# Reading GpSimd's token-number registers without range assertions

**Profile.** How to read it: one execution, slowest core, us unless ns; L and a number is a source line. 1 busy time by engine, 2 the same in 40 slices (tenths; PEclk the granted TensorE clock), 3 DMA queues, 4 the chain that set the end, 5 groups by cost and what they waited for, 6 DMA issues and landing times.

```text
span 1614.0 us, 29603 instructions
## 1 busy us (share of the span) xinstructions
PE 1506.6 (93%) x8022; PEld 702.8 (44%) x8023; DVE 512.5 (32%) x1106; ACT 299.6 (19%) x492; POOL 389.4 (24%) x2384
## 2 busy tenths in 40 slices
PE   7999999999999978999898999989999989999898
PEld 5677776676576522323233332323233323333233
DVE  4665323134652432222222222222222222222233
ACT  3224222122410201111111111111111111111123
POOL 1321202012103013333333332323333333323220
PEclk9999999999999998999999999999999999999999
DMA  5234221216584667999969999969999978999961
GB/s 181 105 116 132 93 72 59 98 57 210 180 260 150 280 279 314 429 429 428 429 282 430 428 429 428 428 277 430 428 428 429 428 333 373 428 429 428 428 240 33
DMA packets 72036, 477.65 MB, mean 296 GB/s; under 512 B 7531, under 2 KB 18340, under 8 KB 47332
## 3 DMA queue, kind: packets, MB, share of 16 engines
q1 hardware_dynamic: 68982, 466.99, 70.9%
q0 software_dynamic: 2480, 8.98, 2.0%
q10 hardware_dynamic: 528, 1.05, 0.2%
HBM read 470.12 MB, written 6.62 MB: 295 GB/s over the span
## 4 chain that ended last, share of the span: by engine, by line
PE 34%; POOLq 29%; issue 18%; POOL 14%; DVE 3%; DMA 1%; ACT 1%; DVEq 0%; ACTq 0%
PE ps L660 33%; POOLq L647 28%; POOL arena L650 14%; POOLq L650 1%; DMA arena<-in_w_in 1%; DVE arena L1649 1%; DMA arena<-in_state_delta 1%; DVE arena L1804 0%; DVE arena L1646 0%; PE ps L739 0%; DVE arena L1711 0%; DMA arena<-in_x_prompt 0%; PE ps L853 0%; DVE arena L1650 0%; PE ps L793 0%
## 5 line engine op out<-in xcount | busy, mean ns | idle before, releaser
L660 PE MATMUL ps<-arena 128*64 128x512 f32 (+11 forms) x7678 | 1460.8, 466 | 90.5 <-DVE arena L1945 79.8
L660 PEld LDWEIGHTS ps<-arena 128*64 128x64 f32 (+7 forms) x7678 | 659.9, 145 | 880.9 <-issue 698.0
L650 POOL COPY arena<-arena 128x8 f32 x2240 | 297.4, 197 | 723.2 <-issue 723.2
L1939 DVE COPY arena<-arena 128x512 f32<-128x512 f32 x35 | 14.9, 427 | 341.0 <-POOL arena L650 341.0
L1931 DVE TENSOR_SCALAR arena<-ps 128x512 f32<-128x512 f32 x35 | 24.2, 692 | 309.7 <-PE ps L660 309.7
L1442 ACT ACTIVATE arena<-ps,arena 128x512 bf16<-128x512 f32 x35 | 24.1, 688 | 363.0 <-DVE arena L1947 363.0
L1437 ACT ACTIVATE arena<-arena 128x512 f32<-128x512 f32 x35 | 22.1, 632 | 348.1 <-DVE arena L1931 348.1
L1437 ACT ACT_TABLE_LOAD x35 | 44.9, 1283 | 10.3 <-DVEq L1909 9.7
L1439 ACT ACTIVATE arena<-ps 128x512 f32<-128x512 f32 x35 | 20.9, 598 | 104.3 <-PE ps L1119 104.3
L1533 DVE SCALAR_TENSOR_TENSOR arena<-arena 128x344 f32<-128x344 f32 x48 | 35.5, 740 | 1.7
L1950 DVE SCALAR_TENSOR_TENSOR arena<-ps,arena 128x512 f32<-128x512 f32 x35 | 26.3, 752 | 26.5 <-ACT arena L1442 26.5
(11 more groups left out here) (287 smaller groups left out, 646.8 us busy)
## 6 DMA issues: line engine op xcount, KB each, us to landing
arena<-in_moe_w SPq DMA_DIRECT2D x192, 2048.0 KB, 15.1
arena<-in_w_in SPq DMA_DIRECT2D x15, 2048.0 KB, 10.8
arena<-in_state_delta POOLq DMA_DIRECT2D x16, 512.0 KB, 6.4
arena<-in_w_proj_a SPq DMA_DIRECT2D x2, 2048.0 KB, 11.3
out_sd_s<-arena SPq DMA_DIRECT2D x8, 512.0 KB, 5.7
arena<-in_w_proj_b SPq DMA_DIRECT2D x2, 2048.0 KB, 11.3
arena<-in_w_out SPq DMA_DIRECT2D x2, 2048.0 KB, 7.9
arena<-in_ple_gate_w SPq DMA_DIRECT2D x2, 2048.0 KB, 23.6
```

What stands on the lines that cost most here:

```text
L650: m = pool.tensor_copy(xg[:, :, s0 + i:s0 + i + 1], h2T[:, :, bass.ds(token, 1)])
L660: return pe.matmul(out, lhsT, rhs, start=first, stop=last, skip_group_check=True)
```

**Timings so far.**

| what | value |
|---|---|
| median of three runs | 1621.0 us (1616.48 to 1621.02) |
| profiled execution, time and span | 1615.82 us, 1614.0 us |
| busy PE, PEld, DVE, ACT, POOL | 93%, 44%, 32%, 19%, 24% of the span |
| chain that ended last | PE 34%, POOLq 29%, issue 18%, POOL 14% |
| of it L660 (matmul), L647, L650 | 33%, 28%, 14% (and POOLq L650 1%) |
| mean granted TensorE clock | 0.977 |
| HBM over the span | 470.12 MB read, 295 GB/s in all |

**Task.**

```python
def moe_ffn(h, router_w, router_b, w1, b1, w2, b2):
    ...
    logits = h.astype(jnp.float32) @ router_w.astype(jnp.float32) + router_b.astype(jnp.float32)
    top_vals, top_idx = lax.top_k(logits, TOP_K)
    gates = jax.nn.softmax(top_vals, axis=-1).astype(h.dtype)
    ...
    xb = h_pad[row_tok].reshape(n_blocks, MOE_BLOCK, d)

    def expert_block(args):
        xe, e = args
        hid = xe @ w1[e] + b1[e]
        gate = jnp.minimum(hid[:, :D_EXPERT], SWIGLU_LIMIT)
        up = jnp.clip(hid[:, D_EXPERT:], -SWIGLU_LIMIT, SWIGLU_LIMIT)
        act = gate * jax.nn.sigmoid(SWIGLU_ALPHA * gate) * (up + 1.0)
        return act @ w2[e] + b2[e]

    yb = lax.map(expert_block, (xb, block_e)).reshape(rows, d) * row_gate[:, None]
    return jnp.zeros((n + 1, d), h.dtype).at[row_tok].add(yb)[:n]
```

**Modification.** The call that loads 32 token numbers into GpSimd's registers declared the range 0 to TOK - 1 and had it checked at run time. It still declares the range; the run-time check is left out. The copies, their order and all semaphores are as before.

```diff
                 for s0 in range(0, SLOTS, 32):
                     _, tokens = nc.values_load_multi_w_load_instructions(token_list[0:1, s0:s0 + 32], engines=[pool.engine],
-                                                                         min_val=0, max_val=TOK - 1)
+                                                                         min_val=0, max_val=TOK - 1,
+                                                                         skip_runtime_bounds_check_because=
+                                                                         "each is the number of at most one token, or zero")
                     for i, token in enumerate(tokens):
                         m = pool.tensor_copy(xg[:, :, s0 + i:s0 + i + 1], h2T[:, :, bass.ds(token, 1)])
```

**Forecast.** GpSimd was taken to pace the loop before, and weight loads at 429 GB/s to limit it after. 12 us at double blocks plus some 4 us at the end gave 16 us, 1619 to 1603 us, range 1588 to 1614.

**After the run.** Run time went down by 1.3%.

| | before | after |
|---|---|---|
| median of six runs each | 1618.59 us (1616.14 to 1621.02) | 1598.99 us (1592.04 to 1600.39) |
| ratio, 95% interval | | 0.9866 (0.9846 to 0.9887) |
| span of the profiled execution | 1614.0 us | 1590.2 us |
| instructions in the trace | 29603 | 25123 |

The change makes the kernel faster. The medians lie 19.6 us apart; the ratio, which is estimated apart from them, makes it 1.3%, about 22 us. The execution that was profiled after the change is the fastest of its six (1592.04 us), so the two profiles lie further apart, 23.8 us.

The account below looks back on a forecast made before the run.

Parts of the forecast that it names:

- GpSimd set the pace before: Loop over 35 expert blocks: GpSimd takes 27.69 us a block, evenly, and TensorE waits for it, 2.3 us a block.
- The check leaves altogether, and GpSimd with it the path: GpSimd's gather: assertion and register operation go for 64 tokens, at least 10.6 us a block; its block falls to 17 us or less.
- Weights at 429 GB/s, 29.3 us an expert, are the next limit: Expert weight loads: 12.58 MB an expert at 429 GB/s take 29.3 us, longer than a block, so they cap the gain.
- TensorE alone at 25.4 us a block: TensorE in the expert loop: without its waits a block would need 27.69 - 2.3 = 25.4 us.
- the 78 us that can't be had: Expert loop: 34 x 2.3 = 78 us if TensorE alone set the pace; mostly unavailable, as weights arrive no faster.
- 12 us regained at the three double blocks: Three experts with two blocks for one load: DMA stalls fall from 42 us to 30 us in all, 12 us gained.
- 10 us of stall for each: Each double block after the change: rest of the first block's down projection, then one unit of the second, 10 us.
- 4 us at the end: Last block of the loop: it follows its load more closely, gaining some 4 us.
- The start, left out: First block of the loop: the prediction has no term for it; gains are counted only at double blocks and the end.

**Why the prediction came out right, and which of its terms missed.**

The main cause: before the change, GpSimd's gather of 64 rows took 27.69 us a block and set the pace of the expert loop. 14.5 us of it were the range checks, which run on GpSimd's sequencer one token at a time (0.227 us each, an operation of 147 ns, an assertion of 18 ns and the gaps between). Without them the gather takes 12.7 us and is off the path, and the loop runs at the rate at which expert weights arrive. That rate caps the gain: of the 20.6 us that the loop and what follows it got shorter in the profiles, 10.7 us are loads that no longer stall behind the first gather, 6.3 us are shorter stalls at the three experts with two blocks, and 2.6 us come at the end. The time fell from 1618.59 to 1598.99 us, and the ratio is 0.9866 (0.9846 to 0.9887).

- **GpSimd set the pace before.** Right. With a third of the expert weights not loaded, the kernel with the checks still took 1617.78 us, beside 1617.28 us with all of them; its 35 blocks stayed 27.7 us apart.
- **The page's busy shares hid it.** TensorE stood at 93%, and GpSimd at 24%, since register work isn't counted as busy. Perfetto Trace Analysis of the Trainium skill (Identifying the Most-Contended Engine) warns that busy time of matmuls is not a good measure of how close TensorE is to its limit. Here it was off by little: TensorE could do a block in 24.93 us, 90% of the 27.69 us at which it showed 93%. What named GpSimd was the chain, and 79.8 us of TensorE's waits that ended on VectorE behind `xg`.
- **The check leaves altogether, and GpSimd with it the path.** Right; I put at least 10.6 us a block on it and it was 14.5 us, as I had left out the gaps between the instructions. The excess made no difference: with half of the checks put back in all blocks but the first, the ratio to the kernel before was 0.9868 (0.9848 to 0.9889), against 0.9866 with none.
- **Weights at 429 GB/s, 29.3 us an expert, are the next limit.** Right. After the change TensorE waits 72.3 us in 59 pieces for landing loads, and without the down weights of 31 experts the changed kernel took 1512.09 us. DMA: Bandwidth & Descriptors of the Trainium skill (Measured) has 425 GB/s for 16 MB issued from GpSimd with the neighbouring core idle; the trace's 429, for loads of 2 MB issued from SyncE, is near it.
- **TensorE alone at 25.4 us a block.** It was 24.93 us in that same kernel with fewer loads, and the working held an error: the mean wait of 79.8 / 35 = 2.3 us that was taken off 27.69 us includes the 14.8 us at the start. Without them it is 65.0 / 34 = 1.9 us, and the difference 25.8 us. The term gave only the 78 us that can't be had, so the sum didn't suffer. But the single wait of 14.8 us, the one that mattered, was hidden in the mean.
- **12 us regained at the three double blocks.** Too large: 6.3 us. I had estimated 10 us of stall for each. They were 12.9, 11.6 and 11.7 us. The second one shows why: after the change the last load ahead of it lands at 1059.8 us, the next is issued at 1068.6 us, 8.8 us later, and that lone load needs 7.8 us where the stream delivers 2 MB in 4.9 us, another 2.9 us, 11.7 us together. The first part was about as estimated; the start-up of a drained queue was left out.
- **4 us at the end.** It was 2.6 us.
- **The start, left out.** This is the step that failed. I counted the loop as 34 equal blocks and put the gain only where the loads stalled at double blocks and at the end. The first gather is exposed: TensorE had finished the whole first block and waited 14.8 us for it, and with no slot coming free the loads fell to 3 GB/s (612 to 617 us). The gather fell from 27.5 to 12.7 us, and the loads' stall at the start from 12.5 to 1.8 us, 10.7 us saved. With the check taken from this one gather alone the kernel took 1604.29 us against 1617.72, more than half of the whole gain; with it taken from all others but not this one, 1608.86 us, 8.9 us less, where the sum had 16.

So the sum of 16 us was close to the 20 to 22 us measured by luck: a term that was missing (10.7 us) outweighed two that were too large (7.1 us together). The pacing by GpSimd and the limit set by the loads were understood; where the time would be saved was understood in part. The slice with 314 GB/s at the loop's start stood in the page's row of GB/s, beside the slices of the double blocks that the prediction did count.

**What to carry to other kernels.**

Register work on a sequencer isn't in an engine's busy time; where "issue" and a queue's own line fill the chain, add up the instructions per iteration there. A run-time check of a value read into a register cost 0.227 us here; for 64 values a block it was more than half of the gather, and it is free only where the engine has that time to spare. When an engine's iteration gets shorter, price the loop's first iteration by itself: what the steady loop hides is fully exposed there, and a stream of loads that then runs at its limit, as here at 429 GB/s, doesn't get the time back.

**What the runs showed of the hardware that I had not expected.**

TensorE's clock fell in some of the gaps that the check left. Before, around the start of one block (TensorE had waited 2.40 us up to 943.53 us). The columns are the window, its us, busy us and instructions of PE, PEld, DVE, ACT and POOL, granted TensorE clock, DMA share, GB/s:

```profile
941.00:943.50 2.50, 0.13 (x2) 0.00 (x0) 1.58 (x5) 0.00 (x0) 0.75 (x6) 1.00 1.00 426
943.50:946.00 2.50, 2.47 (x8) 0.85 (x10) 1.16 (x2) 1.24 (x2) 0.00 (x0) 0.57 1.00 426
946.00:950.00 4.00, 4.00 (x19) 1.27 (x17) 1.49 (x6) 1.36 (x2) 0.00 (x0) 0.84 1.01 430
```

Inside the last two windows the clock was at its lower level of 1.2 GHz (0.50 from 944.5 to 946.5 us), as it was after the 14.8 us at the start (0.50 from 611.2 to 615.2 us). A wait of the same length up to 860.46 us left it at 1.00. The matmuls that follow each of the two waits:

```profile
860.46 16.35 PE L660 MATMUL ps<-arena 128*64 128x512 f32 x84 [2.40 <-DVE arena L1945]
943.53 17.81 PE L660 MATMUL ps<-arena 128*64 128x512 f32 x84 [2.40 <-DVE arena L1945]
```

Of the 34 blocks after the first, 8 took the 17.8 us and most of the others 16.35 us; after the 14.8 us it was 18.55 us. So the clock cost some 14 us of TensorE's time over the loop, 0.4 us a block. After the change TensorE's waits come in pieces of at most 1.3 us and the clock stays at 1.00 through the loop; the mean over the execution rose from 0.977 to 0.994.

This is about half of the gap between a block of before less its waits (27.69 - 65.0 / 34 = 25.8 us, the wait of 14.8 us at the start left aside) and a block without any wait (24.93 us). The rest is there at full clock too: a block that began after a wait of 0.95 us took 25.26 us at 1.00.

```profile
915.84:941.10 25.26, 25.24 (x127) 8.44 (x127) 5.30 (x12) 3.83 (x5) 7.84 (x60) 1.00 1.01 428
943.53:970.30 26.77, 26.74 (x127) 9.08 (x127) 6.10 (x15) 3.83 (x5) 8.49 (x64) 0.94 1.01 428
```

No run shows what the other 0.3 us are.
